# A decoder layer on 8 cores: fillers spread by parts, the last feed-forward group gated in halves, the second norm's steps reordered

**Profile.** The page is one execution under the profiler, slowest core; times in us unless marked ns, Lnnn a source line. Parts: engine busy times, 40 slices in busy tenths (PEclk is TensorE's granted clock), DMA queues, the critical chain, the costliest instruction groups (busy, mean ns, idle before and its releaser), DMA issues.

```text
span 868.5 us, 12638 instructions; the slowest of 8 cores (864.0 to 868.5 us)
## 1 busy us (share of the span) xinstructions
PE 781.8 (90%) x4168; PEld 385.4 (44%) x4248; DVE 452.1 (52%) x740; ACT 220.2 (25%) x384; POOL 313.9 (36%) x333
## 2 busy tenths in 40 slices
PE   0388999999989998899999999999999999999982
PEld 0334445445445444544554444444444444444440
DVE  0046455766466773557558854321124422279778
ACT  1021354435522453622541100011110011112221
POOL 4002235763734573222336610123320036455434
PEclk9689999999999999999999999999999999999995
DMA  8999998762202390248869940146362039782213
GB/s 172 177 155 210 206 187 165 127 97 51 68 25 74 97 146 26 74 75 120 121 75 149 153 62 1 30 92 97 54 94 24 1 62 151 80 101 95 97 49 121
DMA packets 108958, 85.96 MB, mean 99 GB/s; under 512 B 79712, under 2 KB 95328, under 8 KB 108896
## 3 DMA queue, kind: packets, MB, share of 16 engines
q0 software_dynamic: 94640, 39.33, 40.9%
q1 hardware_dynamic: 14256, 45.83, 15.8%
HBM read 116.08 MB, written 8.39 MB: 143 GB/s over the span
## 4 chain that ended last, share of the span: by engine, by line
PE 78%; DVE 8%; issue 5%; DMA 5%; POOL 2%; ACT 1%; DVEq 0%; another core or an unknown queue 0%; POOLq 0%; ACTq 0%
PE ps L598 34%; PE ps L624 16%; PE ps L358 8%; PE ps L367 6%; DMA arena<-w_in 5%; PE ps L437 5%; PE ps L375 3%; PE ps L444 1%; PE ps L352 1%; DVE arena L972 1%; DVE arena L857 1%; DVE arena L900 1%; PE ps L461 1%; DVE arena L889 1%; DVE arena L888 1%
## 5 line engine op out<-in xcount | busy, mean ns | idle before, releaser
L598 PE MATMUL ps<-arena 128*128 128x512 bf16 x1378 | 305.9, 379 | 2.1 <-ACT arena L704 0.5
L598 PEld LDWEIGHTS ps<-arena 128*128 128x128 bf16 x1408 | 137.7, 98 | 164.8 <-issue 0.5
L624 PE MATMUL ps<-arena 128*128 128x512 bf16 x691 | 155.2, 382 | 2.8 <-DVE arena L1055 2.1
L1017 DVE TENSOR_TENSOR arena<-ps,arena 128x512 bf16<-128x512 f32 x88 | 60.5, 690 | 170.2 <-PE ps L598 158.1
L777 ACT ACTIVATE arena<-ps 128x512 f32<-128x512 f32 x88 | 51.9, 594 | 289.0 <-PE ps L598 289.0
L624 PEld LDWEIGHTS ps<-arena 128*128 128x128 bf16 x704 | 69.2, 98 | 86.7 <-issue 4.8
L358 PE MATMUL ps<-arena 128*128 128x512 bf16 x372 | 88.5, 386 | 14.0 <-DMA arena<-w_in 4.0
L1218 POOL TENSOR_TENSOR arena<-arena 128x1024 bf16<-128x1024 f32 x22 | 52.0, 2365 | 99.3 <-PE ps L624 99.2
L367 PE MATMUL ps<-arena 128*128 128x512 bf16 x370 | 86.7, 383 | 0.8
L1152 POOL DMA_DIRECT2D arena<-w_gate x37 | 34.6, 934 | 131.0 <-PE ps L598 130.8
L437 PE MATMUL ps<-arena 128*128 128x512 bf16 x248 | 59.7, 387 | 5.1 <-DVE arena L915 2.9
(11 more groups left out here) (89 smaller groups left out, 783.2 us busy)
## 6 DMA issues: line engine op xcount, KB each, us to landing
arena<-x SPq DMA_DIRECT2D x32, 512.0 KB, 6.9
arena<-w_down SPq DMA_DIRECT2D x22, 512.0 KB, 4.6
arena<-w_gate POOLq DMA_DIRECT2D x37, 256.0 KB, 4.7
arena<-w_up POOLq DMA_DIRECT2D x37, 256.0 KB, 6.2
arena<-ada_w POOLq DMA_DIRECT2D x8, 1024.0 KB, 13.8
arena<-w_in POOLq DMA_DIRECT2D x7, 1024.0 KB, 65.7
out<-arena SPq DMA_DIRECT2D x14, 512.0 KB, 2.6
arena<-ada_w POOLq DMA_DIRECT2D x2, 2048.0 KB, 31.7
```

Source lines behind the costliest of these rows:

```text
L598: ins = e.matmul(ps[pb + gu], lhsT=wgu[w][:, gu, kc, :], rhs=h2T[b][:, kc, :], start=(kc == 0), stop=(kc == 7))
L624: ins = e.matmul(ps[pb + half], lhsT=aT[:, tb, fi, t * 128:(t + 1) * 128], rhs=wd_s[:, fi, half * 512:(half + 1) * 512], start=(fi == 0), ...
L1017: e.tensor_tensor(out=aT[:, b, fi, :], in0=ps[2 * (k % 2) + 1], in1=sgate[k % 4], op=ALU.mult).then_inc(s["dve_a"], 1)
```

**Old kernel.**

| what | before |
|---|---|
| time, median of 3 runs | 871.29 us (869.47 to 871.72) |
| profiled execution, its own time | 870.04 us |
| profiled execution, span of the slowest core | 868.5 us |
| TensorE (PE) busy | 781.8 us, 90% |
| VectorE (DVE) busy | 452.1 us, 52% |
| GpSimd (POOL) busy | 313.9 us, 36% |
| ScalarE (ACT) busy | 220.2 us, 25% |

**Reference program.**

```python
mod = silu(c) @ ada_w + ada_b           # six vectors: shift, scale, gate, twice
h = x * (1 + scale_m) + shift_m
z = h @ w_in                            # short-conv columns and retention columns
y_conv = bg * conv3(cg * xin)
y_ret  = silu(g) * head_groupnorm(retention(rotary(q), rotary(k), v))
mix = concat(y_conv, y_ret) @ w_out
x = layernorm(ALPHA * x + gate_m * mix) * ln1_g + ln1_b
h = x * (1 + scale_f) + shift_f
ff = (silu(h @ w_gate) * (h @ w_up)) @ w_down
x = layernorm(ALPHA * x + gate_f * ff) * ln2_g + ln2_b
```

**Change tried.** The order of the fillers is written anew: the convolution's parts of different column blocks alternate, the `x` transposes of the last block begin one pass earlier, the `h2` transposes stand between the halves of the output projection, and one more output projection is done as a filler. The orders of ScalarE, VectorE and GpSimd follow. In the last group the gating of block 3 is done in two halves of 256 columns, and each tile of the down projection waits for the half that it reads. In the second norm VectorE forms the centred product of tile n right behind its statistics instead of one tile later; GpSimd adds the bias of tile n - 1 behind the reciprocal root of tile n instead of that of n - 2 ahead of it.

```diff
-    F[8] = [x(3, 0, 2), x(3, 2, 4), x(3, 4, 6) + ada(7), x(3, 6, 8)]
-    for n, i in ((9, 12), (11, 15)):
-        c = conv(i)
-        F[n] = [[c[0]], [], [c[1]], [c[2]]]
-    c, d = conv(13), conv(14)
-    F[10] = [[c[0]], [c[1]], [c[2], d[0]], [d[1], d[2]]]
+    F[7][3] += x(3, 0, 2)
+    F[8] = [x(3, 2, 4), x(3, 4, 6), x(3, 6, 8) + ada(7), [("c1", 12)]]
+    F[9] = [[("c2", 12)], [("c1", 13)], [("c3", 12)], [("c2", 13)]]
+    F[10] = [[("c1", 14)], [("c3", 13)], [("c2", 14)], [("c1", 15)]]
+    F[11] = [[("c3", 14)], [], [("c2", 15)], [("c3", 15)]]
...
-    F[15] = [h2(0, 0, 2), h2(0, 2, 3), [a[0]] + h2(0, 3, 4) + [a[1]], h2(0, 4, 5) + [b[0]] + h2(0, 5, 6) + [b[1]]]
-    a, b = out(8), out(9)
-    F[16] = [[a[0]], [a[1]] + h2(0, 6, 8), [b[0], b[1]] + h2(1, 0, 2), h2(1, 2, 4)]
-    F[17] = [h2(1, 4, 5), h2(1, 5, 8), out(10), []]
+    F[15] = [h2(0, 0, 2), h2(0, 2, 4), [a[0]], [a[1]] + h2(0, 4, 5) + [b[0]] + h2(0, 5, 6) + [b[1]]]
+    a, b, c, d = out(8), out(9), out(10), out(11)
+    F[16] = [[a[0]], h2(0, 6, 7) + [a[1]] + h2(0, 7, 8), [b[0]], [b[1]] + h2(1, 0, 1)]
+    F[17] = [h2(1, 1, 2) + [c[0]] + h2(1, 2, 3), [c[1]] + h2(1, 3, 5), h2(1, 5, 6) + [d[0]] + h2(1, 6, 8) + [d[1]], []]
...
-    for fi in range(7):
-        P.append(("gu", k, len(loads) - 7 + fi, 2, fi, 3))
-        k += 1
-        if fi % 2 == 0:
-            P.append(("dn", 2, 8 + fi // 2))
-    P.extend(("dn", 2, n) for n in range(12, 16))
+    for part in (1, 2):
+        for fi in range(7):
+            P.append(("gu", k, len(loads) - 7 + fi, 2, fi, 3, part))
+            k += 1
+            if part == 1 and fi % 2 == 0:
+                P.append(("dn", 2, 8 + fi // 2))
+            if part == 2 and fi in (2, 5):
+                P.append(("dn", 2, 12 + fi // 3))
+    P.extend(("dn", 2, n) for n in range(14, 16))
...
+PART = {0: slice(0, 512), 1: slice(0, 256), 2: slice(256, 512)}
...
@@ VectorE, second norm
-            def finish_x2(n):
+            def center_half(n, half):
+                hs = slice(half * 512, (half + 1) * 512)
                 e.wait_ge(s["dve_mv2"], n + 1)
...
+            def finish_half(n, half):
...
                     if p[1] == 2:
-                        if 1 <= n < NT - 1:
-                            center_x2(n - 1)
                         e.wait_ge(s["dve_dn"], 2 * NT * 2 + 2 * n + 2)
                         if n >= 2:
                             e.wait_ge(s["pl_ve2"], n - 1)
                         stats(R[n], l2[n % 2], s["dve_bn2"], s["dve_mv2"], n)
-            finish_x2(NT - 2)
-            finish_x2(NT - 1)
+                        if n < NT - 1:
+                            center_x2(n)
+            center_half(NT - 1, 0)
+            center_half(NT - 1, 1)
+            for n in (NT - 2, NT - 1):
+                for half in range(2):
+                    finish_half(n, half)
...
@@ GpSimd
                     n = p[2]
-                    if 2 <= n:
-                        affine_x2(n - 2)
                     rstd_row(n, l2[n % 2], s["dve_mv2"], s["pl_ve2"], s["pl_rstd2"], s["act_x2"])
+                    if 1 <= n < NT - 1:
+                        affine_x2(n - 1)
```

More of the change, by code:

```diff
@@ L104, in gu @@
         nonlocal k
-        P.append(("gu", k, len(loads) - 1 if li is None else li, gi, fi, b))
+        P.append(("gu", k, len(loads) - 1 if li is None else li, gi, fi, b, 0))
         k += 1
@@ L114, in ffn_order @@
         P.append(("aff", fi))
-        P.append(("out", 11 + fi))
-    extra = {3: [("out", 14), ("h2", 2, 0)], 4: [("out", 15), ("h2", 2, 1)], 5: [("h2", 2, 2), ("h2", 2, 3), ("norm", 15)],
+        P.append(("out", 12 + fi))
+    extra = {3: [("out", 15), ("h2", 2, 0)], 4: [("h2", 2, 1), ("h2", 2, 2)], 5: [("h2", 2, 3), ("norm", 15)],
              6: [("h2", 3, 0), ("h2", 3, 1)], 7: [("h2", 3, 2), ("h2", 3, 3)]}
@@ L328, in build @@
         load_first = [min(k for k in range(len(GU)) if GU[k][0] == i) for i in range(len(LOADS))]
-        a_done = {(gi, b): max(k for k in range(len(GU)) if GU[k][1] == gi and GU[k][3] == b) + 1 for gi in range(3) for b in range(4)}
+        a_done = {(gi, b, t): max(k for k in range(len(GU)) if GU[k][1] == gi and GU[k][3] == b and PART[GU[k][4]].start <= 128 * t) + 1
+                  for gi in range(3) for b in range(4) for t in range(4)}
         def wslot(li):
@@ L586, in gate_up @@
             def gate_up(k):
-                li, gi, fi, b = GU[k]
-                w, pb = wslot(li), 2 * (k % 2)
+                li, gi, fi, b, part = GU[k]
+                w, pb, cs = wslot(li), 2 * (k % 2), PART[part]
+                ncol = cs.stop - cs.start
                 e.wait_ge(d_wgu[w], wcount(li))
@@ L597, in gate_up @@
                     for kc in range(8):
-                        ins = e.matmul(ps[pb + gu], lhsT=wgu[w][:, gu, kc, :], rhs=h2T[b][:, kc, :], start=(kc == 0), stop=(kc == 7))
+                        ins = e.matmul(ps[pb + gu][:, 0:ncol], lhsT=wgu[w][:, gu, kc, :], rhs=h2T[b][:, kc, cs],
+                                       start=(kc == 0), stop=(kc == 7))
                     ins.then_inc(s["pe_gu"], 1)
@@ L619, in down @@
                 ng = FF_GROUPS[gi][1] - FF_GROUPS[gi][0]
-                e.wait_ge(s["dve_a"], a_done[gi, tb])
+                e.wait_ge(s["dve_a"], a_done[gi, tb, t])
                 e.wait_ge(s["pl_wd"], FF_GROUPS[gi][1])
@@ L635, in _ @@
             retention(NT - 1)
-            gate_up(0)
             for it in FILL[16][2]:
                 fill(it)
-            gate_up(1)
+            gate_up(0)
             for it in FILL[16][3]:
                 fill(it)
-            transpose_y(NT - 1)
+            gate_up(1)
             for it in FILL[17][0]:
                 fill(it)
+            transpose_y(NT - 1)
+            for it in FILL[17][1]:
+                fill(it)
             gate_up(2)
-            for it in FILL[17][1] + FILL[17][2]:
+            for it in FILL[17][2]:
                 fill(it)
@@ L744, in _ @@
                 qk_evac(n - 1)
+                if n >= 13:
+                    x1_norm(2 * n - 26)
                 if n == 1:
@@ L769, in _ @@
                     fill(it)
-                if 12 <= n < 15:
-                    x1_norm(2 * n - 24)
             def silu(k):
@@ L776, in silu @@
                     e.wait_ge(s["dve_a"], k - 3)
-                e.activation(out=sgate[k % 4], in_=ps[2 * (k % 2)], func=AF.Silu).then_inc(s["act_si"], 1)
+                cs = PART[GU[k][4]]
+                ncol = cs.stop - cs.start
+                e.activation(out=sgate[k % 4][:, 0:ncol], in_=ps[2 * (k % 2)][:, 0:ncol], func=AF.Silu).then_inc(s["act_si"], 1)
             qk_evac(NT - 1)
+            fill(FILL[16][1][0])
             x1_norm(6)
-            for it in FILL[16][0] + FILL[16][1]:
-                fill(it)
+            fill(FILL[16][1][2])
             y_evac(NT - 2)
             x1_norm(7)
+            norm_heads(NT - 1)
             silu(0)
-            norm_heads(NT - 1)
-            for it in FILL[16][2]:
+            for it in FILL[16][3]:
                 fill(it)
@@ L790, in _ @@
             silu(1)
-            for it in FILL[16][3]:
-                fill(it)
-            y_evac(NT - 1)
             for it in FILL[17][0]:
@@ L796, in _ @@
             x1_norm(9)
+            y_evac(NT - 1)
+            for it in FILL[17][1]:
+                fill(it)
             silu(2)
-            for it in FILL[17][1] + FILL[17][2]:
+            x1_norm(10)
+            for it in FILL[17][2]:
                 fill(it)
@@ L988, in _ @@
                 for it in before_S:
-                    fill(it)
+                    if it[0] != "c2":
+                        fill(it)
                 mask(n - 1)
@@ L996, in _ @@
                     shift_row1(2 * n - 25)
-                for it in before_qk:
+                for it in [i for i in before_S if i[0] == "c2"] + before_qk:
                     gated([it])
@@ L1003, in _ @@
                     rotate(2 * n + 1, n, 1)
+                for it in before_vg:
+                    if it[0] == "ada":
+                        fill(it)
                 gated(before_vg)
@@ L1007, in _ @@
                 for it in before_vg:
-                    fill(it)
+                    if it[0] != "ada":
+                        fill(it)
                 for it in after:
@@ L1013, in glu @@
             def glu(k):
-                li, gi, fi, b = GU[k]
+                li, gi, fi, b, part = GU[k]
+                cs = PART[part]
+                ncol = cs.stop - cs.start
                 e.wait_ge(s["pe_gu"], 2 * k + 2)
                 e.wait_ge(s["act_si"], k + 1)
-                e.tensor_tensor(out=aT[:, b, fi, :], in0=ps[2 * (k % 2) + 1], in1=sgate[k % 4], op=ALU.mult).then_inc(s["dve_a"], 1)
-            shift_row1(6)
+                e.tensor_tensor(out=aT[:, b, fi, cs], in0=ps[2 * (k % 2) + 1][:, 0:ncol], in1=sgate[k % 4][:, 0:ncol],
+                                op=ALU.mult).then_inc(s["dve_a"], 1)
             for it in FILL[16][0]:
@@ L1022, in _ @@
```

(31 more changed lines are left out.)

**Forecast.** The prediction took TensorE to set the pace over most of the kernel and VectorE to end last in the tail. It summed 871.3 - 4 - 6 = 861.3 us, took 862.0 us as likeliest, range 856.0 to 867.5 us.

**Outcome.** The kernel now needs 1.3% less time.

| what | before | after |
|---|---|---|
| time, median | 871.29 us (869.47 to 871.72, 3 runs) | 858.74 us (858.47 to 860.26, 4 runs) |
| profiled execution, its own time | 870.04 us | 859.0 us |
| its span, slowest core | 868.5 us | 857.5 us |

The ratio is 0.9869, 95% interval 0.9855 to 0.9883: faster by 1.3%. Runs in which the cores of a die were disturbed are left out of every time and comparison here: one of four of before (957.31 us; with it the median is 871.50 us), later four of twelve of before (with them the median is 870.52 us), one of nine with one small addition moved, and two of four with GpSimd's addition taken away.

What follows compares the result with a forecast made beforehand.

Steps and rivals of the forecast that it cites:

- Spreading the fillers' parts is worth about 4 us, most of two pauses of 2.9 and 2.3 us.: Mixer's loop: other matmuls between a bank's use and reuse remove most of two TensorE pauses totalling 5.2 us; about 4 us.
- The centred product directly behind the statistics no longer meets GpSimd's addition: 6.1 us.: Tail, second norm: product starts before GpSimd has its reciprocal root; 2.0 us less on each of three tiles, 6.1 us.
- What the split brings VectorE earlier and what TensorE waits for it cancel.: Last group: tiles 12 and 13 start earlier, but TensorE may wait some 4 us for smaller gate pieces; about zero net.
- TensorE loses its clock in the last 60 us and the time ends at 875 us.: Strongest slower case: TensorE waits for half-size gating, addition meets next product; about 875 us; slower by over 0.3%: chance 0.06.

**Why the forecast of the total held, and two of its terms did not.**

The change made the kernel 1.3% faster, 871.29 to 858.74 us, and the main cause is the mixer's loop, not the tail: with the filler orders changed alone the kernel took 861.29 us beside 870.16 us, some 8 us less by the ratio of the runs (0.9908). The forecast was 862.0 us, range 856.0 to 867.5 us, so the total was right, in part by luck: it had 4 us for the fillers and 6 us for the tail, and the fillers gave about twice their 4 us, while the tail gave only 2.8 us. The two errors went against each other.

- **"Spreading the fillers' parts is worth about 4 us, most of two pauses of 2.9 and 2.3 us."** The mechanism was right (other matmuls between a PSUM bank's use and its reuse), the size too small, and one of the two pauses was the wrong one. The 2.9 us wait for the residual's statistics only broke into four waits of at most 0.9 us, 3.1 us together. The 2.3 us wait behind the convolution's gating went. Most of the gain came from waits that the forecast did not count. About 2.55 us: a small addition, which drains a bank of the modulation's matmuls, stood in VectorE's order behind the convolution's gating and three taps, though its data were long there, and TensorE waited 1.05 us for it in three passes; with that addition moved ahead of the gating, alone, in the kernel before, the stretch of these passes (fourth to seventh tile) fell from 47.0 to 44.5 us and the time by 0.4%. About 3.4 us on the mean of the cores and 4.7 us on the slowest, between the seventh and the twelfth tile: the pass with six convolution fillers, whose 2.3 us wait also left TensorE at a lower clock on two of eight cores (0.94 granted from 235 to 262 us, 1.00 on the others), and waits for ScalarE behind the x transposes. These are read from the traces; no run tried them one by one. Reading only the two longest waits missed that many waits of about 1 us add up where TensorE sets the pace.
- **"The centred product directly behind the statistics no longer meets GpSimd's addition: 6.1 us."** Right. With fillers and norm order but no split, the time from the first down projection to the end was 361.2 us against 366.7 us with the fillers alone: 5.5 us. With the order left old and GpSimd's addition cut to 8 columns, the same stretch took 360.5 us: 6.2 us. The last three products fell from 3.3 to 1.3 us. In before ten of the 14 products were held (2.31 to 4.05 us); the forecast rightly counted only the last three, where VectorE and not TensorE ends last.
  The Trainium skill, page "SBUF — State Buffer", section "Who interferes with whom", states that a VectorE instruction with two SBUF inputs contends with a GpSimd instruction that reads SBUF, and that the order of issue decides which of the two blocks. The trace agrees: the product, both inputs in SBUF, waited out most of an addition that had started 0.12 us earlier (839.85 and 839.97 us in before), while the residual's addition, which reads one input from PSUM, kept its 1.28 us under GpSimd's addition in the run without the split.
- **"What the split brings VectorE earlier and what TensorE waits for it cancel."** This step failed. Without the split the rest of the change took 855.55 us, and the stretch from the first down projection to the end 361.2 us against 364.0 us with it: the split gave back 2.8 us. The forecast had counted some 4 us of waits; the trace showed 1.45, 1.09 and 2.95 us, 5.5 us together, and behind the last of them, on six of eight cores, the last two down projections took 7.89 us at a mean granted clock of 0.78, where the two other cores took 6.20 us at 1.00. It had also overlooked that the split alone already keeps the last three products and GpSimd's addition apart (1.28 us each in the old order too; five products ahead of them were still held, 3.32 to 1.77 us), so its gain and that of the norm's order are partly the same gain.
- **The cost of the split is one of order, not of size.** With VectorE's gating pieces put ahead of the centred product, all else as in the change, the kernel took 853.52 us: the waits of 1.45 and 1.09 us went, the 2.95 us became 1.5 us, and the granted clock stayed at 1.00 through the last down projections. In this order the split gains 2.0 us over no split (853.52 and 855.55 us).
- **"TensorE loses its clock in the last 60 us and the time ends at 875 us."** The clock did fall, but for a part of one stretch behind one wait, and on six of eight cores, worth 1.7 us there.

The time fell by 12.6 us between these medians, the slowest core's span by 11.0 us and the spans' mean by 10.3 us. Some of the first difference is the spread of the runs: over all runs of before that are counted here the median is 869.93 us, 11.2 us above the change. What stays open: 0.8 us of the spans' mean lie ahead of the first scores, where nothing was changed, and the waits between the seventh and the twelfth tile were not told apart by a run.

**What to carry to other kernels.**

Where an engine's order is fixed, put the small piece that the bottleneck engine waits for ahead of the large piece that nothing waits for; here the finer split cost 2.8 us in the old order of gating and product and gained 2.3 us in the new one, from the first down projection to the end. Sum the short waits of the bottleneck engine, do not stop at the two longest. Two changes that remove the same collision are not worth the sum of what each is worth alone, so try each without the other.

**What the runs showed of the hardware.**

A VectorE instruction can be held far beyond its own size. In the kernel before, an addition of two columns (it copies them, adding zeros) took 2.30 us in the pass with six convolution fillers, under a GpSimd multiplication of 1024 columns; in another pass, with no arithmetic of GpSimd beside it, the same line took 0.15 us (VectorE and GpSimd lines of the timeline of before):

```profile
157.05 0.15 DVE L859 TENSOR_TENSOR arena<-arena 128x2 f32<-128x2 f32 x1
```

```profile
237.55 2.30 DVE L859 TENSOR_TENSOR arena<-arena 128x2 f32<-128x2 f32 x1
```

```profile
237.23 2.60 POOL L1176 TENSOR_TENSOR arena<-arena 128x1024 bf16<-128x1024 f32 x1 [0.16 <-issue]
```

TensorE's 2.3 us wait in that pass follows from it: behind the held addition stand the last tap and the convolution's gating, and TensorE's next filler waits for the gating:

```profile
240.62 0.69 DVE L868 TENSOR_TENSOR arena<-ps,arena 128x512 bf16<-128x512 f32 x1
...
241.45 2.60 PE L358 MATMUL ps<-arena 128*128 128x512 bf16 x8 [2.32 <-DVE arena L868]
```

In after the same line is still held for 2.31 us in one pass, and on this slowest core TensorE does not wait for the gating behind it: there the new order of fillers covers the delay and does not remove it (timeline of after):

```profile
252.34 2.31 DVE L872 TENSOR_TENSOR arena<-arena 128x2 f32<-128x2 f32 x1
```

The holding goes the other way round too: in after, GpSimd's reciprocal root of one column, issued under the product, takes 1.34 us (at 827.59 us) where it took 0.55 us in the kernel before:

```profile
839.34 0.55 POOL L1140 TENSOR_TENSOR arena<-arena 128x1 f32<-128x1 f32 x1
```

At 0.55 us it would have ended some 0.4 us before the product did; so it is likely this delay that puts GpSimd's long addition behind the product, which no run tried by itself.

TensorE's granted clock fell after waits as short as 2.1 us, and not on every core that had the wait. In the kernel before it fell after the 2.3 us wait on two of eight cores, after the 2.9 us wait on four, and after a 2.1 us wait for VectorE in the tail on six. The 14 matmuls behind that last wait took 4.87 us on the slowest core, where the granted clock of their stretch was 0.65, and 3.18 us on core 1, where it was 1.00; both cores took 366.7 us from the first down projection to the end, because VectorE ends last there. In after it fell behind the 2.95 us wait of the tail on six of eight cores.
